# Placing the top-k tiles outside the residual rows, and moving four weight casts and loads in a routed encoder layer

## The diff under test

The gate `end_s5` is split. VectorE and TensorE begin the top-k when the affinities are done; the tiles of the top-k are taken from the top of memory that was free of rows, before the rows `xs[6]`, `xs[11]` to `xs[15]`, `g1` and `b1` are given back. GpSimd still waits for all row stores before it loads chunks 3 and 4, and the end of stage 6, which gates stage 7, now holds the row stores too. In stage 5 three of the four casts and all four loads of chunks 1 and 2 move to other row tiles.

```diff
--- before.py
+++ after.py
@@ -1120,21 +1120,21 @@
             e.tensor_tensor(out=xs[t][:], in0=xs[t][:], in1=b1[:], op=ALU.add).then_inc(pool_r, 1)
             e.wait_ge(pool_r, 2 * t + 2)
             e.dma_start(out=macc[t * 128:(t + 1) * 128, :], in_=xs[t][:]).then_inc(store_sem(t), 16)
-            if t == 1:
+            if t == 2:
                 cast_chunks(e, NC3 + 1, NC3 + 2)
             if t == 5:
+                cast_chunks(e, NC3 + 2, NC3 + 3)
+            if t == 7:
                 e.wait_ge(st_ma, 16 * 4)
                 load_up(e, 1)
-            if t == 7:
+            if t == 9:
                 e.wait_ge(st_mb, 16 * 2)
                 load_down(e, 1)
-                cast_chunks(e, NC3 + 2, NC3 + 3)
-            if t == 9:
                 e.wait_ge(pe_at, 8)
                 load_down(e, 2)
-            if t == 11:
+            if t == 10:
                 cast_chunks(e, NC3 + 3, NC3 + 4)
-            if t == 12:
+            if t == 14:
                 e.wait_ge(st_mc, 16 * 4)
                 load_up(e, 2)
 
@@ -1292,30 +1292,34 @@
                 e.wait_ge(dve_mx, t + 1)
                 e.tensor_scalar(out=nmx[p][:], in0=smx[p][:], scalar1=-1.0, scalar2=None, op0=ALU.mult).then_inc(dve_ng, 1)
 
-    end_s5 = [(dve_aff, NT), (act_se, NT), (pe_lb, NT), (pool_r, 2 * NT), (st_ma, 16 * 4), (st_mb, 16 * 2), (st_mc, 16 * 4), (st_macc, 16 * 6)]
-    ar.release(rsA, nmA, *attnT, convT, wo, wr, wrg, g0, g1, b1, bcol, bhl, o32, xs[6], *xs[11:], *h1T, *lgT, *smx, *nmx, *ssum, *srec, *sex)
+    end_s5 = [(dve_aff, NT), (act_se, NT), (pe_lb, NT)]
+    rows_stored = [(pool_r, 2 * NT), (st_ma, 16 * 4), (st_mb, 16 * 2), (st_mc, 16 * 4), (st_macc, 16 * 6)]
+    ar.release(rsA, nmA, *attnT, convT, wo, wr, wrg, g0, bcol, bhl, o32, *h1T, *lgT, *smx, *nmx, *ssum, *srec, *sex)
     ln_free(lnC)
     ar.flush()
 
 
+    A8 = ar.alloc("A8", [128, 256], F32, top=True)
+    junk = [ar.alloc("junk", [128, 256], F32, top=True) for _ in range(3)]
...
+    ahl = ar.alloc("ahl", [128, NT * E, 4], BF16, top=True)
+    affp = ar.alloc("affp", [128, 2, 128], F32, top=True)
+
+    ar.release(g1, b1, xs[6], *xs[11:])
+    ar.flush()
     wgu = wgu + [ar.alloc("wgu", [128, 2, 8, FG], BF16) for _ in range(3, NWB)]
     wdb = wdb + [ar.alloc("wdb", [128, FPC, D], BF16) for _ in range(3, NWB)]
-    A8 = ar.alloc("A8", [128, 256], F32)
-    junk = [ar.alloc("junk", [128, 256], F32) for _ in range(3)]
...
-    ahl = ar.alloc("ahl", [128, NT * E, 4], BF16)
-    affp = ar.alloc("affp", [128, 2, 128], F32)
 
     dve_tk = sem("dve_topk")
     pe_tk = sem("pe_topk")
@@ -1333,10 +1337,12 @@
 
     def sp_s6(e):
         gate(e, end_s5)
+        gate(e, rows_stored)
         e.wait_ge(precast, 32 * len(PRE))
 
     def pool_s6(e):
         gate(e, end_s5)
+        gate(e, rows_stored)
         for c in range(3, NWB):
             load_chunk(e, c)
         cast_chunks(e, NC3 + 4, len(PRE))
@@ -1406,7 +1412,7 @@
                 i_ = e.matmul(bank(5)[:, t * 16:(t + 1) * 16], lhsT=lhs, rhs=mask_tok[:, t2_ * 16:(t2_ + 1) * 16], start=(t2_ == 0), stop=(t2_ == t))
         i_.then_inc(pe_tk, 1)
 
-    end_s6 = [(dve_tk, n_tk1 + 8)]
+    end_s6 = [(dve_tk, n_tk1 + 8)] + rows_stored
     ar.release(A8, *junk, gmat, cand, jvec, thr, cnt, cnt2, ge3, nge, gmatb, mask8, mask_tok, tp, affp)
     ar.flush()
```

More of the change, by code:

```diff
@@ L1293, in dve_s5 @@
                 e.tensor_scalar(out=nmx[p][:], in0=smx[p][:], scalar1=-1.0, scalar2=None, op0=ALU.mult).then_inc(dve_ng, 1)
-    end_s5 = [(dve_aff, NT), (act_se, NT), (pe_lb, NT), (pool_r, 2 * NT), (st_ma, 16 * 4), (st_mb, 16 * 2), (st_mc, 16 * 4), (st_macc, 16 * 6)]
-    ar.release(rsA, nmA, *attnT, convT, wo, wr, wrg, g0, g1, b1, bcol, bhl, o32, xs[6], *xs[11:], *h1T, *lgT, *smx, *nmx, *ssum, *srec, *sex)
+    end_s5 = [(dve_aff, NT), (act_se, NT), (pe_lb, NT)]
+    rows_stored = [(pool_r, 2 * NT), (st_ma, 16 * 4), (st_mb, 16 * 2), (st_mc, 16 * 4), (st_macc, 16 * 6)]
+    ar.release(rsA, nmA, *attnT, convT, wo, wr, wrg, g0, bcol, bhl, o32, *h1T, *lgT, *smx, *nmx, *ssum, *srec, *sex)
     ln_free(lnC)
+    ar.flush()
+    A8 = ar.alloc("A8", [128, 256], F32, top=True)
+    junk = [ar.alloc("junk", [128, 256], F32, top=True) for _ in range(3)]
+    NRD = NBIS // 2
+    cand = ar.alloc("cand", [128, 3], F32, top=True)
+    jvec = ar.alloc("jvec", [128, 3], F32, top=True)
+    cnt = ar.alloc("cnt", [128, 3], F32, top=True)
+    ge3 = ar.alloc("ge3", [128, 3], F32, top=True)
+    nge = ar.alloc("nge", [128, 1], F32, top=True)
+    cnt2 = ar.alloc("cnt2", [128, 3], BF16, top=True)
+    gmatb = ar.alloc("gmatb", [128, 128], BF16, top=True)
+    thr = ar.alloc("thr", [128, 1], F32, top=True)
+    mask8 = ar.alloc("mask8", [128, 256], BF16, top=True)
+    mask_tok = ar.alloc("mask_tok", [128, NT * E], BF16, top=True)
+    posm = ar.alloc("posm", [128, NT * E], F32, top=True)
+    ahl = ar.alloc("ahl", [128, NT * E, 4], BF16, top=True)
+    affp = ar.alloc("affp", [128, 2, 128], F32, top=True)
+    ar.release(g1, b1, xs[6], *xs[11:])
     ar.flush()
```

## What the kernel has to compute

```python
# per sequence: 2048 tokens x 1024
h = layer_norm(ALPHA * h + mix, ln1_g, ln1_b)          # mix: attention and convolution, projected by w_o
affinity = softmax(h @ w_router)                       # 2048 x 16 experts
gates, idx = top_k(affinity.T, 256)                    # every expert picks 256 tokens
for e in range(16):
    xg = h[idx[e]]
    y  = (silu(xg @ w_gate[e]) * (xg @ w_up[e])) @ w_down[e] * gates[e]
    moe[idx[e]] += y
out = layer_norm(ALPHA * h + moe, ln2_g, ln2_b)
```

## Baseline

| | before |
|---|---|
| time, median of 3 runs | 2053.23 us |
| profiled execution: its own time | 2051.69 us |
| profiled execution: span of the slowest core (core 6) | 2050.6 us |
| spans of the 8 cores | 2023.7 to 2050.6 us |
| TensorE matmul busy | 1584.5 us (77%) |
| VectorE, ScalarE, GpSimd busy | 29%, 35%, 13% |
| waits of TensorE on weight loads (`wgu`), stages 6 to 8 | 83.8 us in 11 waits |
| share of the chain that ended last in stores of `moe_acc` rows | 5% |

### Profiler output for the unedited kernel

The page is one execution under the profiler, slowest core; times in us unless marked ns, Lnnn a source line. Parts: engine busy times, 40 slices in busy tenths (PEclk is TensorE's granted clock), DMA queues, the critical chain, the costliest instruction groups (busy, mean ns, idle before and its releaser), DMA issues.

```text
span 2050.6 us, 32666 instructions; the slowest of 8 cores (2023.7 to 2050.6 us)
## 1 busy us (share of the span) xinstructions
PE 1584.5 (77%) x12506; PEld 1060.8 (52%) x12506; DVE 599.5 (29%) x1462; ACT 708.8 (35%) x1051; POOL 260.5 (13%) x266
## 2 busy tenths in 40 slices
PE   3999858788778895019999699788969979879950
PEld 1444323354444453017777477666757657657730
DVE  6531157413222663061111111111102201111118
ACT  3513346799886553002222022211212112112216
POOL 0101240201000454300100011010110101001000
PEclk8999979999998998559999899999989989989985
DMA  8799999999997999894999999999999999999947
GB/s 191 161 111 111 110 109 112 114 177 155 111 109 128 142 167 151 145 149 78 192 204 228 197 189 207 227 182 209 203 197 213 198 206 200 204 213 181 226 96 293
DMA packets 46248, 348.31 MB, mean 170 GB/s; under 512 B 7136, under 2 KB 8544, under 8 KB 27504
## 3 DMA queue, kind: packets, MB, share of 16 engines
q0 software_dynamic: 27760, 242.64, 79.6%
q1 hardware_dynamic: 18336, 103.58, 15.6%
HBM read 517.44 MB, written 105.91 MB: 304 GB/s over the span
## 4 chain that ended last, share of the span: by engine, by line
PE 57%; ACT 12%; DMA 8%; DVE 7%; issue 7%; another core or an unknown queue 5%; POOL 3%; DVEq 0%; ACTq 0%; SPq 0%; POOLq 0%
PE ps L1479 11%; PE ps L1481 10%; PE ps L1460 10%; PE ps L1496 10%; ACT ptb L992 8%; DMA moe_acc<-xs 5%; PE ps L516 5%; DMA moe_acc<-yg,idxi 3%; PE ps L457 1%; PE ps L956 1%; PE ps L459 1%; POOL xs L1120 1%; POOL xs L1118 1%; PE ps L657 1%
## 5 line engine op out<-in xcount | busy, mean ns | idle before, releaser
L1564 DVE TENSOR_TENSOR actT<-ps,sa 128x256 bf16<-128x256 f32 x256 | 108.7, 424 | 852.4 <-ACT sa L1524 836.0
L1479 PE MATMUL ps<-xgT,wgu 128*128 128x256 bf16 x2048 | 272.2, 277 | 100.8 <-DMA wgu<-w_gu 83.8
L1524 ACT ACTIVATE sa<-ps 128x256 f32<-128x256 f32 x256 | 98.3, 384 | 659.9 <-PE ps L1481 659.9
L1479 PEld LDWEIGHTS ps<-xgT,wgu 128*128 128x128 bf16 x2048 | 201.5, 99 | 179.4 <-issue 113.4
L1496 PE MATMUL ps<-wdb,actT 128*128 128x512 bf16 x1024 | 265.0, 385 | 13.8 <-DMA wdb<-w_down 13.8
L1481 PE MATMUL ps<-xgT,wgu 128*128 128x256 bf16 x2048 | 271.3, 276 | 0.0
L992 ACT ACTIVATE ptb<-ps 128x1536 bf16<-128x1536 f32 x171 | 231.7, 1497 | 28.4 <-PE ps L956 27.9
L1460 PE MATMUL ps<-Pm,h1b 128*128 128x256 bf16 x2048 | 229.0, 275 | 0.0
L1481 PEld LDWEIGHTS ps<-xgT,wgu 128*128 128x128 bf16 x2048 | 203.2, 99 | 26.2
L1460 PEld LDWEIGHTS ps<-Pm,h1b 128*128 128x128 bf16 x2048 | 201.8, 99 | 27.7
L956 PE MATMUL ps<-qT,kT 128*128 128x512 bf16 x512 | 145.2, 393 | 37.4 <-ACT ptb L992 27.6
(11 more groups left out here) (228 smaller groups left out, 1516.1 us busy)
## 6 DMA issues: line engine op xcount, KB each, us to landing
wgu<-w_gu POOLq DMA_DIRECT2D x41, 2048.0 KB, 55.4
w_gu_bf<-w_gu POOLq DMA_DIRECT2D x23, 2048.0 KB, 90.1
wgu<-w_gu_bf SPq DMA_DIRECT2D x23, 2048.0 KB, 22.4
wdb<-w_down POOLq DMA_DIRECT2D x41, 1024.0 KB, 63.2
w_down_bf<-w_down POOLq DMA_DIRECT2D x23, 1024.0 KB, 102.5
wdb<-w_down_bf SPq DMA_DIRECT2D x23, 1024.0 KB, 32.8
xt<-x SPq DMA_DIRECT2D x16, 512.0 KB, 8.1
xs<-x POOLq DMA_DIRECT2D x16, 512.0 KB, 44.2
```

The source lines that it names most:

```text
L1479: e.matmul(gb[:, 0:CAP], lhsT=wgu[s][:, 0, k, j * 128:(j + 1) * 128], rhs=xgT[:, k, :], start=(k == 0), stop=(k == 7))
L1524: e.activation(out=sa[ft % 2][:], in_=bank(4 + ft % 2)[:, 0:CAP], func=AF.Silu).then_inc(act_sa, 1)
L1564: e.tensor_tensor(out=actT[n % 4][:], in0=bank(4 + ft % 2)[:, CAP:2 * CAP], in1=sa[ft % 2][:], op=ALU.mult).then_inc(dve_at, 1)
```

## On the chip

Change in run time: -1.1%.

The kernel takes 2031.3 us (median) against 2055.4 us before; the ratio is 0.9887, with a 95% interval of 0.986 to 0.9914. That is about 23 us less. (Some executions had the cores of one die at a lower clock; ratios and intervals here rest on the others, so a median named beside them can differ a little.)

What follows compares the result with a forecast made beforehand. The prediction took the DMA engines to bound the kernel's later part, so only closed DMA idle time counts: 2053 - 25.5 gives about 2027 us, with a range of 2008 to 2042 and chance 0.91 of faster.

Steps and rivals of the forecast that it cites:

- The top-k leaves the path; the experts start 49 us sooner: Between affinities and experts: top-k runs from 811 to about 860 beside the last stores; stage 7 begins about 865, not 914.
- The last store stays at about 865: End of the row stores: same transfers stand ahead of the last row, DMA engines nearly full (0.86), so about 865 us.
- Only closed DMA idle time counts, 25.5 us: Stretch with all five slots full, until 954.03: DMA idle of 9.7 + 15.8 = 25.5 us closes, first slot free about 905.
- The rest of the lead is lost to waits for weights: Later in the experts, DMA share 1.01: an earlier start only makes TensorE wait more for weights; whole 49 us would give 2004.
- The feared side: Last row, stored behind chunk 2's load: landing 60 us later, experts begin at 925, time about 2064 us; slower given 0.03.
- The new order of casts and loads: Stage 5: casts and loads only change places, the same transfers stand ahead of the last row; no gain counted for it.

## Review

### Why the prediction was right

The main cause of the 23 us is DMA idle time that went away. From about 960 us on, the 16 DMA engines bring weights nearly without a pause (share 1.01) and set when the kernel ends. In the kernel before they stood idle for 25.7 us (mean of the cores) between 917 and 960 us, because all five weight slots were full and the first came free only at 948. Starting the top-k at once after the affinities frees it at 907, and 1.3 us of that idle time are left. With one extra cast, about 25 us of DMA work that nobody needs, put into the same place of both kernels, the change was worth nothing: they took 1.0014 and 1.0009 of the time before.

Point by point:

- **The top-k leaves the path; the experts start 49 us sooner.** The mechanism was right, the term too large. The start moved by 40.2 us. The affinities ended 7.6 us later, at 816.2 instead of 808.6, and the top-k then took some 52 us against 48.9. So the top-k and not the last row store (862.1) ended last. The 49 us assumed that GpSimd's row work, moved to stand beside VectorE's, is free. It isn't, as the last section shows.
- **The last store stays at about 865.** Measured 862.1 against 860.3 before, mean of the cores. The same bytes went ahead of it in another order.
- **Only closed DMA idle time counts, 25.5 us.** Right in cause and size. The forecast was about 2027 us, and 2031.3 were measured. The idle time between 917 and 960 fell by 24.4 us, the last matmul came 21.1 us sooner, the time fell by 23 to 24 us. The 9 us that the start fell short didn't matter, since 40 us of lead were still more than the hole: the first slot came free at 907, where about 905 was said.
- **The rest of the lead is lost to waits for weights.** Shown. With half the weight bytes, where no such wait is left, the experts take 945.3 us before and 945.4 us after, and 37.4 of 37.5 us reach the last matmul, mean of the cores. (The slowest core, which is the metric, gained only 19 us there; why stays open.) With full weights they take 1058.5 and 1077.6 us. Of these 19 us, 13.8 are waits for weights (89.7 us before and 103.5 after). Another 5.9 are slower matmuls, a term that the forecast did not name: the granted clock of core 6 from 960 to 1200 us is 0.94 after and was 0.97. It goes with the waits: behind a wait of 6.73 us on core 6 the clock was 0.50 and eight matmuls took 1.86 us, where eight of the same form took 1.04 us ahead of it at clock 1.00. With the extra cast in both kernels, a lead of 34.7 us met 34.7 us of added waits.
- **The feared side, the last row landing 60 us later.** It did not happen: the last row landed 1.8 us later, mean of the cores. GpSimd's last wait for a store grew (41.0 against 27.1 us on core 6), but it began at 819.8 and not at 838.4, so it ended 4.7 us earlier there.
- **The new order of casts and loads** was given no value, and alone it has none (with it alone the kernel took 1.0004 of the time before, 0.9987 to 1.0022). The top-k tiles off the rows and the split gate, without the new order, give the whole gain (0.9879, 0.9831 to 0.9926).

### What to carry to other kernels

When a later stage is bound by transfers, price an earlier start by the idle time of the DMA engines that it closes, not by the time that it takes off the compute path: here a lead of 40 us was worth 21 to 24, because 24.4 us of idle were there to close. To see whether a hole is the whole story, fill it with useless transfers in both versions; if their difference goes to zero, it is, as it was here. After such a change the next gain has to be looked for in fewer or faster bytes, since a still earlier start finds almost no hole behind it (1.3 us are left here); no run here tried that.

### What the runs showed of the hardware

GpSimd's row work holds up some of VectorE's instructions where the two meet. Both of GpSimd's operations on a row tile take about 2.35 us. Core 6 of after, in stage 5:

```profile
778.90 2.41 DVE L1261 TENSOR_SCALAR aff<-sex,srec 128x16 f32<-128x16 f32 x1
778.93 2.34 POOL L1118 TENSOR_TENSOR xs<-xs,g 128x1024 f32<-128x1024 f32 x1 [0.55 <-PE ps L1168]
781.22 0.14 DVE L1284 SCALAR_TENSOR_TENSOR lnCnm<-lnCmv,lnCrs 128x1 f32<-128x1 f32 x1
...
781.46 1.24 ACT L1233 ACTIVATE xs<-xs,lnCnm,lnCrs 128x1024 f32<-128x1024 f32 x1 [2.31 <-DVE lnCnm L1284]
```

The affinity takes 2.41 us, where the same instruction takes 0.23 us alone; `lnCnm` comes only then, and ScalarE waits 2.31 us for it. In the groups of VectorE the mean of the tiny `lnCnm` went from 161 ns (before) to 550 ns (after); the median is 160 and 159 ns, and the longest went from 254 to 2327 ns: only a few of the sixteen are held up. Core 6 after, stage 5:

```profile
L1284 DVE SCALAR_TENSOR_TENSOR lnCnm<-lnCmv,lnCrs 128x1 f32<-128x1 f32 x16 | 8.8, 550 | 15.8 <-ACT lnCrs L1231 15.6
```

In the kernel before, GpSimd stood waiting for stores twice (19.7 and 25.1 us on core 6) and did its last three rows after stage 5, with VectorE idle. The changed order puts most of this work into stage 5. From the first to the last affinity it takes 117.7 us before, 118.5 with the tiles alone, 123.1 with the order alone and 123.5 in the whole change (means of the cores). That is 5.8 us of the 7.6 by which the affinities end later; the other 1.8 are there at the first affinity. With the old order kept and only the tiles moved, the last three rows meet the top-k instead. Core 6 of that kernel:

```profile
824.17 2.70 DVE L1374 SCALAR_TENSOR_TENSOR thr<-nge,thr 128x1 f32<-128x1 f32 x1
824.50 2.35 POOL L1118 TENSOR_TENSOR xs<-xs,g 128x1024 f32<-128x1024 f32 x1
826.98 2.38 DVE L1376 TENSOR_SCALAR cand<-jvec,thr 128x3 f32<-128x3 f32 x1
826.99 2.34 POOL L1120 TENSOR_TENSOR xs<-xs,b 128x1024 f32<-128x1024 f32 x1
...
830.49 2.35 POOL L1118 TENSOR_TENSOR xs<-xs,g 128x1024 f32<-128x1024 f32 x1
830.68 0.08 DVE L1368 DVE_READ_ACCUMULATOR junk<-A,cand 128x1 f32 x1
830.87 2.01 DVE L1370 CAST cnt<-cnt 128x3 bf16<-128x3 f32 x1
```

Updates of one and three elements take 2.0 to 2.7 us, against 0.16, 0.17 (the cast) and 0.23 us when alone, and the top-k takes 59 us (809.0 to 868.4, means of the cores) where it takes 52 in the whole change. Stage 7 starts at 868.4 and 868.6, so it comes to the same. The counts, 256 columns with an accumulator, are not held up. On core 0 of the same kernel three of them run inside one GpSimd operation and keep the 0.47 to 0.48 us that they take alone:

```profile
811.93 2.34 POOL L1120 TENSOR_TENSOR xs<-xs,b 128x1024 f32<-128x1024 f32 x1
811.95 0.48 DVE L1368 TENSOR_SCALAR_CACHE_REDUCE junk<-A,cand 128x256 f32<-128x256 f32 x1
...
812.75 0.47 DVE L1368 TENSOR_SCALAR_CACHE_REDUCE junk<-A,cand 128x256 f32<-128x256 f32 x1
```

The Trainium skill, "SBUF — State Buffer", section "Who interferes with whom", says that VectorE and GpSimd share a pair of ports which one instruction holds to its end; that a VectorE instruction with two SBUF inputs (beside a GpSimd instruction that reads SBUF), and `tensor_scalar` and casts in their two-port modes, contend for it; and that `tensor_scalar` writing its accumulator doesn't. The rows above agree on who is held up: `scalar_tensor_tensor` with its two inputs 2.70 us, plain `tensor_scalar` 2.38 and 2.41 us, the cast 2.01 us, the accumulating form 0.48 us. The held-up ones end with GpSimd's operation, to within 0.05 us. Which of the two goes first can't be read off the start times: three of the four held-up instructions start 0.01 to 0.33 us before GpSimd's and still end with it.
